# Weights cast by GpSimd's own DMAs, a second place for x, and new order tables in an eight-core encoder layer

## The edit

The weights are no longer loaded by SP and cast by POOL's own arithmetic: POOL issues 15 DMAs from float32 in HBM to bf16 in Wp and Wo, each with a semaphore of its own. The first waits until unit 0 of x has landed, the sixth until unit 1 has, the twelfth until unit 2 has. The factors that the casting of w_out carried go to the copy of V (`ve`, scale 0.5) and to the affine of the LayerNorm (`half`, times 0.25). R is then free at the start and takes x of unit 1 (XR), which SP loads at once. ET is made after the squares of unit 0 on ACT, and after `xn` of unit 0 on DVE. The waits on `s_cast` in the stages are dropped. All tables but SP_ORDER are new, with new banks.

```diff
...
-    rb@4 sc10@6 cv0@1 oa0@2 sc11@6 ob0 oa1@0 sc12@6 ob1 k@4 pv00@5 v@2 gl0@3 pv01@5 gv0@4 oa2@0
...
+    rb@4 cv0@1 cv1@3 sc11@6 pv00@5 oa0@0 sc12@6 ob0 oa1@2 pv01@5 ob1 k@4 sc20@6 gl0@0 gv0@1 v@4
...
 PE_FIRST = (
     "ss0@4 ss1 ss2 ss3",
-    "rb@3 k@0 v@1 gl0@2 gv0@0 gl1@1 gv1@2 gl2@0 gv2@1 gl3@2 gv3@0 ss0@4 ss1 ss2 ss3",
-    "rb@3 k@1 v@2 gl0@0 gv0@1 gl1@2 gv1@3 gl2@0 gv2@1 gl3@2 gv3@3 q0@0 q1@1 ss0@4 q2@2 q3@3 ss1 ga0@0 ga1@1 ss2 "
-    "ga2@2 ga3@3 ss3 gc0@0 gc1@1 gc2@2 gc3@3")
+    "rb@3 k@0 v@1 gl0@2 gv0@5 gl1@6 gv1@7 ss0@4 ss1 ss2 ss3 gl2@0 gv2@1 gl3@2 gv3@5",
+    "rb@3 k@6 v@7 gl0@0 gv0@1 gl1@2 gv1@5 gl2@6 gv2@7 gl3@0 gv3@1 ss0@4 ss1 ss2 ss3 q0@2 q1@5 q2@6 q3@7 "
+    "ga0@0 ga1@1 ga2@2 ga3@5 gc0@0 gc1@1 gc2@2 gc3@3")
 ACT_FIRST = (
-    "sq0 sq1 sq2 sq3",
-    "ke ve gt0 gt1 gt2 gt3 sq0 sq1 sq2 sq3",
-    "ke ve gt0 gt1 gt2 gt3 sink qe0 qe1 sq0 qe2 qe3 sq1 gat0 gat1 sq2 gat2 gat3 sq3 gct0 gct1 gct2 gct3")
+    "sq0 sq1 sq2 sq3 et",
+    "sq0 sq1 sq2 sq3 ke ve gt0 gt1 gt2 gt3",
+    "ke ve sink gt0 sq0 gt1 sq1 gt2 sq2 gt3 sq3 qe0 qe1 qe2 qe3 gat0 gat1 gat2 gat3 gct0 gct1 gct2 gct3")
 DVE_FIRST = (
     "rstd",
-    "xn0 xn1 xn2 xn3 gu0 gu1 gu2 gu3 rstd",
-    "xs xn0 xn1 xn2 xn3 gu0 gu1 gu2 gu3 half gad0 gad1 gad2 rstd gad3 gcd0 gcd1 gcd2 gcd3")
+    "xn0 xn1 xn2 xn3 xs+1 et gu0 gu1 rstd gu2 gu3",
+    "xn0 xn1 xn2 xn3 gu0 gu1 gu2 gu3 half rstd gad0 gad1 gad2 gad3 gcd0 gcd1 gcd2 gcd3")
...
+POOL_FIRST = (
+    "w0 w1 w2 w3 w4 w5 w6 w7 w8 w9 w10",
+    "w11 w12 w13 w14",
+    "")
 SP_FIRST = (
-    "ldt w0 w1 w2 w3 w4 c w5",
-    "ldt w6 w7 w8 w9 w10",
-    "ldt w11 w12 R w13 w14")
+    "ldt ldt+1 c",
+    "",
+    "ldt R")
...
```

The pieces of the code (SP's load, R, PE's wait for weights, ACT's ET, `ve`, `half`, `xs`, `xn`, `gu`, POOL's DMAs):

```diff
...
 
-    first_use = {("k", 0, ()): 1, ("q", 1, (0,)): 6, ("q", 1, (2,)): 7, ("ga", 1, (0,)): 9, ("gc", 1, (0,)): 10,
-                 ("gc", 1, (2,)): 11, ("oa", 0, (0,)): 15}
-    first_use.update({("gl", 0, (c,)): c + 2 for c in range(4)})
+    first_use = {("k", 0, ()): (0,), ("q", 1, (0,)): (5,), ("q", 1, (2,)): (6,), ("ga", 1, (0,)): (7, 8),
...
         dww, id32, identf, Di = late[:, 0:128], late[:, 128:160], late[:, 256:384], late[:, 384:512].bitcast(I32)
 
-        Rf = R[:, :, :, :].rearrange("p a b c -> p (a b c)").bitcast(F32)
-        places = [Rf[:, 0:2048], Rf[:, 2048:4096],
-                  PT[:, :, :, :, :].rearrange("p a b c d -> p (a b c d)").bitcast(F32)[:, 0:2048],
-                  XTOK[:, :, :].rearrange("p a b -> p (a b)"), T1[:, :, :].rearrange("p a b -> p (a b)")]
-
-        def place_of(n):
-
-            return (n % 5, n // 5) if n < 10 else (2 + (n - 10) % 3, 2 + (n - 10) // 3)
-
-        def cast_before(n):
-            return n - 4 if n < 10 else n - 2
+        XR = R[:, :, :, :].rearrange("p a b c -> p (a b c)").bitcast(F32)[:, 0:KC * 512].rearrange("p (k c) -> p k c", k=KC)
+
+        def x_of(u):
+            return XR if u == 1 else XT
...
                         seg, j = divmod(x - 1, per_seg)
-                        released(h, ("rb", x - 1, ()))
-                        h.dma_start(out=XT[:, :, :], in_=xT_d[seg, :, :, 512 * j + 256:512 * j + 768]).then_inc(s_xt, 16)
+                        if x >= 2:
+
+                            released(h, ("rb", 0 if x == 2 else x - 1, ()))
+                        h.dma_start(out=x_of(x)[:, :, :], in_=xT_d[seg, :, :, 512 * j + 256:512 * j + 768]).then_inc(s_xr if x == 1 else s_xt, 16)
                 elif kind == "R":
 
                     for c in range(4):
                         released(h, ("gv", x, (c,)))
                     if x == 1:
 
-                        h.wait_ge(s_cast, 7)
+                        released(h, ("rb", 1, ()))
                     else:
 
                         for c in range(4):
@@ -348,8 +340,6 @@
                     n = 4 * x + ix[0]
                     if n >= 2:
                         h.wait_ge(s_st[n % 2], 16 * (n // 2))
-                    else:
-                        h.wait_ge(s_cast, 15)
                     h.dma_start(out=XTOK[:, n % 2, :], in_=xtok_d[n // 32, 128 * (n % 32):128 * (n % 32) + 128, :]).then_inc(s_xl[n % 2], 16)
                 elif kind == "st":
...
@@ -388,8 +378,8 @@
                 if first_proj.get(x) == stage:
 
                     released(t, ("rb", x, ()))
-                if stage in first_use:
-                    t.wait_ge(s_cast, first_use[stage])
+                for n in first_use.get(stage, ()):
+                    t.wait_ge(s_w[n], 16)
...
@@ -521,38 +511,41 @@
                         released(a, ({"gt": "gv", "gat": "ga", "gct": "gc"}[kind], x, ix))
                 return TH[:, n % 3, :]
 
...
             for kind, x, ix, _ in act_walk:
                 stage = (kind, x, ix)
-                if kind == "sink":
+                if kind == "et":
+                    a.wait_ge(s_df, 1)
+                    a.activation(out=Dabs, in_=Df, func=AF.Abs).then_inc(s_dabs, 1)
+                    for hd in range(8):
...
+                                 in_=P.rearrange("p (a d) -> p a d", a=8), func=AF.Copy, scale=0.5).then_inc(release(("v", x, ())), 1)
                 elif kind == "qe":
...
                     v.wait_ge(s_const["cvec"], 16)
                     v.tensor_scalar(out=cvec[:, 12:20], in0=cvec[:, 4:12], scalar1=0.5, scalar2=None,
+                                    op0=ALU.mult).then_inc(s_half, 1)
+
+                    v.wait_ge(s_half, 1)
+                    v.tensor_scalar(out=cvec[:, 4:12], in0=cvec[:, 4:12], scalar1=0.25, scalar2=None,
...
                 elif kind == "xs":
 
-                    filled(v, last_proj[x - 1])
+                    if x >= 2:
+                        filled(v, last_proj[x - 1])
+                    else:
+                        released(v, ("rb", 0, ()))
                     if x == 1:
...
@@ -722,10 +719,11 @@
                     if ix[0] == 0:
                         if x:
                             v.wait_ge(s_xsh, x + 1)
+                            filled(v, last_proj[x - 1])
                         filled(v, rb)
                     P = PS[use[rb][0]]
...
                         if x == 1:
+                            released(v, ("gv", 0, (3,)))
...
                                 op=ALU.mult).then_inc(s_dg, 1)
 
-            for n in range(15):
-                at, before = place_of(n)
-                g.wait_ge(s_w[at], 16 * (before + 1))
-                if n < 11:
-                    g.tensor_copy(out=Wp[:, :, 256 * n:256 * n + 256],
-                                  in_=places[at].rearrange("p (k c) -> p k c", k=KC)).then_inc(s_cast, 1)
-                else:
-                    g.tensor_scalar(out=Wo[:, 2 * (n - 11):2 * (n - 11) + 2, :].rearrange("p k c -> p (k c)"), in0=places[at],
-                                    scalar1=(0.5 if n < 13 else 0.25), scalar2=None, op0=ALU.mult).then_inc(s_cast, 1)
-
             for kind, x, ix, _ in pool_walk:
-                if kind == "yp":
+                if kind == "w":
+
+
+                    if x == 0:
+                        g.wait_ge(s_xt, 32)
+                    elif x == 5:
+                        g.wait_ge(s_xr, 16)
+                    elif x == 11:
+                        g.wait_ge(s_xt, 48)
+                    if x < 11:
+                        g.dma_start(out=Wp[:, :, 256 * x:256 * x + 256],
+                                    in_=win_d[x, :, :].rearrange("p (k c) -> p k c", k=KC)).then_inc(s_w[x], 16)
+                    else:
+                        g.dma_start(out=Wo[:, 2 * (x - 11):2 * (x - 11) + 2, :],
+                                    in_=wout_d[x - 11, :, :].rearrange("p (k c) -> p k c", k=2)).then_inc(s_w[x], 16)
+                elif kind == "yp":
...
```

More of the change, by code:

```diff
@@ L33 @@
 PE_ORDER = """
[L34 to L38 removed]
+    rb@4 cv0@1 cv1@3 sc11@6 pv00@5 oa0@0 sc12@6 ob0 oa1@2 pv01@5 ob1 k@4 sc20@6 gl0@0 gv0@1 v@4
+    sc21@6 tr0@5 oa2@2 gl1@0 sc22@6 ob2 gv1@1 pv10@5 sb0@4 sc30@6 gl2@0 pv11@5 gv2@1 oa3@2 tr1@5
+    sc31@6 sb1 ob3 sc32@6 gl3@0 gv3@1 cv2@2 pv20@5 cv3@3 sb2 pv21@5 q0@0 sb3 q1@1 tr2@5 ss0@2 q2@3
+    ss1 pv30@5 ga0@0 lnr@1 lnm@3 ss2 q3@4 pv31@5 ss3 ga1@0 ga2@4 sc00+1@6 gc0@2 ga3@0 sc01+1@6 tr3@5
+    gc1@4 sc02+1@6 gc2@0 gc3@2 sc10+1@6
 """
 ACT_ORDER = """
[L41 to L43 removed]
+    gct3-1 ex10 ya0 yb0 ya1 ex11 yb1 ex12 oq0 ke ex20 gt0 oq1 ve mt0 ex21 sq0 sq1 gt1 ex22 gt2 oq2
+    ex30 mt1 ex31 ex32 oq3 gt3 ya2 yb2 ya3 yb3 qe0 qe1 mt2 sq2 qe2 sq3 gat0 ta0 qe3 ta1 gat1 ex00+1
+    gat2 gct0 gat3 mt3 ex01+1 ta2 gct1 ex02+1 gct2 ta3
 """
 DVE_ORDER = """
[L46 to L49 removed]
+    xs y3-1 gcd2-1 mu01 mu02 gcd3-1 xn0 xn1 pd00 xn2 xn3 pd01 mu10 od0 ma00 mu11 ma01 mu12 od1 of0
+    gu0 mu20 of1 mu21 mu22 gu1 pd10 od2 ma10 pd11 ma11 gu2 mu30 of2 mu31 od3 mu32 gu3 of3 pd20 ma20
+    pd21 ma21 lnd pd30 ma30 gad0 td0 td1 rstd y0 gad1 pd31 y1 ma31 gad2 td2 gad3 gcd0 td3 y2 gcd1
+    mu00+1
 """
 POOL_ORDER = """
[L52 removed]
+    z3-1 yp0 yp1 op0 op1 op2 op3 yp2 yp3 z0 z1 z2
 """
```

87 lines of the change are left out of this document (35 added, 52 removed).

## The computation

```python
h = rms_norm(x, norm_g)
proj = h @ w_in                       # 1024 x 2816
q, k, v, g_attn, u_conv, g_conv = jnp.split(proj, SPLITS, axis=-1)
attn = windowed_gqa(q, k, v, sink)    # 8 query, 2 kv heads of 64; |t-s| <= 128; bias -m_h|t-s|; sink logit
conv = conformer_conv(u_conv, ...)    # GLU, depthwise conv of width 31, LayerNorm, swish
mix = jnp.concatenate([attn * jax.nn.silu(g_attn), conv * jax.nn.silu(g_conv)], axis=-1)
x = x + mix @ w_out                   # 1024 x 1024
y = rms_norm(x, final_g)
```

## Where the time went without the edit

| | us |
|---|---|
| median of 3 runs (lowest, highest) | 1361.59 (1361.27, 1364.2) |
| the profiled execution, its own time | 1361.91 |
| its span on the slowest core, core 0 | 1360.4 |
| spans of the eight cores | 1354.0 to 1360.4 |
| busy on core 0: PE, DVE, ACT, POOL | 1194.4, 892.8, 700.6, 231.1 |
| mean granted PE clock, by core | 0.972 to 0.974 |

### One profiled run, no edit

One profiled execution on the slowest core, in us unless ns is written; L12 is line 12 of the kernel. 1 busy time (PEld: TensorE's weight loads), 2 busy tenths in 40 slices (PEclk: granted clock), 3 DMA queues, 4 the chain that ended last, 5 costly groups with the idle time before them and its releaser, 6 DMA issues.

```text
span 1360.4 us, 28636 instructions; the slowest of 8 cores (1354.0 to 1360.4 us)
## 1 busy us (share of the span) xinstructions
PE 1194.4 (88%) x9599; PEld 594.8 (44%) x9744; DVE 892.8 (66%) x1773; ACT 700.6 (52%) x1029; POOL 231.1 (17%) x283
## 2 busy tenths in 40 slices
PE   1676899999999999999999999999999999999744
PEld 0332444444444544444444444444444445444321
DVE  6324577676858586776858586776768585866652
ACT  3213464555555464655556554745555555646431
POOL 5333011111211111111112111111112111111120
PEclk9888899999999999999999999999999999999968
DMA  8653233434241434434341424334342414324212
GB/s 259 226 158 93 79 82 125 128 125 128 75 134 47 170 82 143 109 125 129 103 133 59 151 61 155 98 130 123 125 129 90 126 49 162 81 94 98 84 41 93
DMA packets 77470, 156.47 MB, mean 115 GB/s; under 512 B 7440, under 2 KB 42512, under 8 KB 75408
## 3 DMA queue, kind: packets, MB, share of 16 engines
q1 hardware_dynamic: 77328, 154.63, 37.4%
HBM read 85.66 MB, written 33.55 MB: 88 GB/s over the span
## 4 chain that ended last, share of the span: by engine, by line
PE 72%; DVE 11%; issue 7%; ACT 7%; POOL 1%; DMA 1%; DVEq 0%; ACTq 0%; POOLq 0%; SPq 0%
PE ps L372 28%; PE ps L506 16%; PE ps L423 7%; PE ps L473 6%; PE ps L453 3%; PE ps L442 3%; PE ps L380 3%; PE ps L414 2%; ACT sb_TH L644 2%; DVE sb_XN L728 2%; ACT sb_T L646 2%; DVE sb_SGC L739 1%; DVE sb_T L813 1%; ACT sb_PT L599 1%; PE ps L401 1%
## 5 line engine op out<-in xcount | busy, mean ns | idle before, releaser
L372 PE MATMUL ps<-sb_XN,sb_Wp 128*128 128x512 bf16 x2165 | 514.5, 383 | 40.2 <-DVE sb_SGA L739 19.4
L372 PEld LDWEIGHTS ps<-sb_XN,sb_Wp 128*128 128x128 bf16 x2248 | 208.8, 98 | 280.7 <-issue 52.7
L599 ACT ACTIVATE sb_PT<-ps 128x1024 bf16<-128x1024 f32 x188 | 191.8, 1020 | 90.0 <-PE ps L442 85.7
L506 PE MATMUL ps<-sb_Wo,sb_MTA 128*128 128x512 bf16 x465 | 127.2, 387 | 45.7 <-DVE sb_SGC L739 24.9
L757 DVE SCALAR_TENSOR_TENSOR sb_HB<-sb_TH,ps 128x512 bf16<-128x512 f32 x68 | 46.6, 686 | 153.8 <-PE ps L372 149.9
L883 POOL TENSOR_TENSOR sb_MTC<-sb_T,sb_SGC 128x512 bf16<-128x512 f32 x64 | 74.2, 1159 | 402.1 <-DVE sb_T L825 402.1
L762 DVE TENSOR_TENSOR sb_PT<-sb_PT,sb_ET 128x1024 bf16<-128x1024 bf16 x192 | 130.9, 688 | 10.4 <-ACT sb_PT L599 10.2
L506 PE MATMUL ps<-sb_Wo,sb_MTC 128*128 128x512 bf16 x512 | 133.9, 385 | 0.0
L832 DVE TENSOR_TENSOR sb_XTOK<-ps,sb_XTOK 128x1024 f32<-128x1024 f32 x64 | 78.2, 1221 | 78.4 <-PE ps L506 73.6
L651 ACT ACTIVATE sb_TH<-sb_XTOK 128x1024 bf16<-128x1024 f32 x64 | 67.5, 1055 | 116.5 <-DVE sb_XTOK L832 116.5
L473 PE MATMUL ps<-sb_R,sb_DG 128*32 128x512 bf16 x2048 | 123.4, 383 | 1.5 <-DVE sb_XTOK L832 1.5
(11 more groups left out here) (90 smaller groups left out, 1454.4 us busy)
## 6 DMA issues: line engine op xcount, KB each, us to landing
sb_R<-sb_HB SPq DMA_DIRECT2D x256, 135.0 KB, 3.1
sb_XT<-xT SPq DMA_DIRECT2D x16, 2048.0 KB, 9.8
sb_XTOK<-xtok SPq DMA_DIRECT2D x64, 512.0 KB, 3.6
y<-sb_XTOK SPq DMA_DIRECT2D x64, 512.0 KB, 3.1
sb_R<-w_in SPq DMA_DIRECT2D x4, 1024.0 KB, 15.2
sb_PT<-w_in SPq DMA_DIRECT2D x3, 1024.0 KB, 17.6
sb_XT<-xT SPq DMA_DIRECT2D x2, 1024.0 KB, 9.2
sb_XTOK<-w_in SPq DMA_DIRECT2D x2, 1024.0 KB, 20.1
```

Of the source, the lines that this page charges most:

```text
L372: m = t.matmul(P, lhsT=Wp[:, kc, c0:c0 + 128], rhs=XN[:, kc, x0:x0 + 512], start=(kc == 0), stop=(kc == KC - 1))
L506: m = t.matmul(PS[b + half], lhsT=MT[:, kc % 4, i * 128:(i + 1) * 128], rhs=Wo[:, kc, half * 512:half * 512 + 512], start=(kc == 0), stop= ...
L599: a.activation(out=PT[:, i % 2, kb, :, :], in_=PSA[:, b:b + 2, :], func=AF.Exp, scale=0.125, bias=kbias[:, kcol:kcol + 1] if edge else 0.0 ...
```

## Measured

The kernel now needs 3.7% less time.

| | before | changed |
|---|---|---|
| median us (lowest) | 1361.98 (1361.27) | 1312.85 (1309.62) |
| span of the profiled execution | 1360.4, core 0 | 1307.7, core 6 |
| the last gc3 of unit 1 ends | 130.5 | 108.95 |
| a middle period | 75.38 | 73.36 |

Ratio of the times 0.9629, interval 0.9603 to 0.9654: faster by 3.7%, 49 us by the medians. One of the four runs of the changed kernel took 1496 us with one die at a clock of 0.84, and is left out of the ratio. The forecast was 1294, with 1284 to 1322 as its range: the time lies in the range, 19 above the forecast and above the 1286 to 1304 that the forecast gave its likeliest case.

What follows compares the result with a forecast made beforehand. PE's work bounds the middle and chains between engines bound the head and end. Gains 5.4 + 20.8 + 0 + 2 + 31.5 + 7.5 = 67.2 us take 1361.9 to 1294.7, forecast as 1294, range 1284 to 1322.

Steps and rivals of the forecast that it cites:

- likeliest case: Whole kernel: all terms come as summed, 1294 us, own range 1286 to 1304; chance 0.60.
- A: Head: weights issued by POOL land late, gc3 of unit 1 some 25 us later, 1320 us; chance 0.12.
- B: Middle periods: waits only move, to ga3, gc1 and gc2; period stays near 75, 1325 us; chance 0.15.
- signs: Trace marks: k near 32, gc3 near 104, periods 73.1 without gaps over 0.5, clock 1.00, weights in time.
- 1. Head to k of unit 0: Start to k of unit 0: earlier squares and a quiet inverse root, k at 31.7, gain 5.4 us.
- such a clash: Head: POOL writing DMAs while DVE works; nothing added by the row, a few us once by the rule.
- 2. k of unit 0 to gc3 of unit 1: Units 0 and 1: 72.5 us instead of 93.3, from inverse root's place, gc2's banks and squares; gain 20.8.
- 3. The weights: Head: pieces land 5 us per MB, hidden by the projections of units 0 and 1; nothing added.
- 4. Period 0: First period, gc3 to gc3: 70 us instead of 72.0, gain 2, bounds 0 and 7.
- 5. The middle: 14 middle periods: gaps ahead of oa0 and the last gc go, 2.25 us each, gain 31.5.
- C: Middle: PE's granted clock falls, slower than before; at 0.81 the time is 1530 us; chance 0.06.
- 6. The last stage: Last window: shorter td0-to-z3 chain, shorter queue, earlier reload; gain 7.5 us, bounds 2 and 11.

Runs made afterwards that it cites:

- tighter head: Changed kernel with early distance factors, first scores between ga and gc, and squares' sums, inverse root and rb reordered in the first lists: 1302.46 us, ratio 0.9563.
- e6: Changed kernel with the first scores, exp and mu put between ga and gc of the last first list: 1304.95 us, ratio 0.9582.
- e9: Kernel before with gcd3 ahead of xn0, gad3 ahead of y1, and cv1 (with ya1, yb1) ahead of oa0: 1323.14 us, ratio 0.9715.

## Review

### Why the prediction was right, and where its numbers were not

Direction and range held. The forecast of the likeliest case, 1286 to 1304, did not: the time lies in the stated range because that had been widened to 1322 for A and B, and B did not come and A only in waits of about 1 us on four cores. So the hit is in good part luck. Of the signs, the clock and the missing gaps came as stated and the middle period nearly (73.36 for 73.1); gc3 of unit 1 did not end near 104 (108.95), and not every piece landed before its stage. The sum was 67.2 and the spans give 52.7; term by term, on the slowest core of each:

**1. Head to k of unit 0: 5.4 forecast, 3.2 measured.** The inverse root is quiet as forecast (3.7 us against 3.3), the start-up of ACT is 1.28 against 1.3 allowed. x landed at 16.4 on the core that counts, 1.6 later than in the trace of before, where POOL's and SP's transfers behind it were others; on the other cores k starts at 31.5 to 32.9, around the forecast of 31.7. The core that was slowest before was also the last of its eight to start k: by the medians of the eight cores k of unit 0 comes 2.5 us earlier (35.0 to 32.5), and gc3 of unit 1 ends 19.4 earlier. POOL wrote the six later pieces beside the inverse root in 0.87 us each, no longer than the first five, and one instruction of DVE took 0.64 there instead of 0.23, so the few us that I mentioned for such a clash did not come.

**2. k of unit 0 to gc3 of unit 1: 72.5 forecast, 75.0 measured** (33.98 to 108.95). The first part, 29.1, came at 29.4. The second came at 45.6 instead of 43.4: I costed v and q behind the waits at full clock, and v took 2.9 us instead of 1.8, the four q 8.2 instead of 6.9. That the order of the lists carries most of this gain is shown by the run with the old lists, 14 us, of which part is a wait for weights.

**3. The weights: 0 forecast, 0 measured on the slowest core, 0.5 to 1.5 on four others, and never with the room I gave.** I let the pieces land one after another, 5 us apart, the fourth at 35 and the fifth at 40. In the tighter head they are there at 46.7 and 51.2, and the changed kernel wants them at 49.7 and 53.1. Six more pieces are issued from 22.8 on, and the pieces under way seem to share the DMA engines: the mean over all eleven is (73.4 - 17.0) / 11 = 5.1 us each, yet the early ones come late. As the changed kernel issues them 1.2 later than the tighter one, its cover on this core was 1 to 2 us, not 8, an estimate from the other kernel's landings; on the four cores that start k 1 to 2.5 us earlier it was gone. For the last pieces the room was there: the eleventh lands at 73 and is wanted at 105. Rival A had the right mechanism for the first pieces, at a small price.

**4. Period 0: a gain of 2 forecast, a loss of 2.9 measured** (72.0 to 74.9). This is the one term with the wrong sign. From gc3 of unit 1 to k I forecast 15.4 and it took 17.95, and from k to the next gc3 55 and it took 57.0. The 15.4 were the 13.1 of the kernel before and 2.3 more, about what cv1 and pv00 take at full clock, and no more waiting. But PE's waits up to k add up to 7.1 us, where they were 5.2, and cv0 with cv1 take 2.3 more than cv0 alone did, for 1.8. The low clock by itself is not new here. The kernel before had it too, in the 13.1 that I built on: rb took 2.0, cv0 3.0 and k 2.9, at a granted clock of 0.56 from 134.80 to 140.30 and 0.52 in k:

```profile
134.80 2.07 PE L380 MATMUL ps<-sb_RSC,sb_SEL 128*128 128x128 f32 x8
...
137.34 3.03 PE L473 MATMUL ps<-sb_R,sb_DG 128*32 128x512 bf16 x32
...
142.93 0.51 PE L442 MATMUL ps<-sb_QT,sb_KT 64*128 64x512 bf16 x2 [2.23 <-ACT sb_PT L599]
143.77 3.02 PE L372 MATMUL ps<-sb_XN,sb_Wp 128*128 128x512 bf16 x7 [0.33 <-DVE sb_PT L762]
```

With these scores between ga and gc, as in every other period, 6.4 us come off (e6). By its rows these are the three waits of 1.3 to 1.5 us and some 2.6 us that rb, cv0 and cv1 gain at full clock; no run parts the two.

**5. The middle: 31.5 forecast, 29.4 measured**, from gc3 to gc3 over the 14 periods (1055.4 to 1026.0; 14 times the difference of two usual periods is 28.3, and some periods before are longer than 75.38). Both gaps went, and in e9, which has the old order but for three moves, the period fell by 75.38 - 72.85 = 2.53, a little more than the 2.45 I counted. But the new order costs PE 0.51 us a period in longer stages, a cost that I didn't look for. As to the cause, I blamed the two xn ahead of gcd3. That step was wrong: it is worth 0.3 us a period. z3 on POOL holds gcd3, and what ended the wait is cv1 on PE ahead of oa0, as the runs with one and with both show. My layout of the new order had cv1 in it, so the number came out right for a reason I had not named. Neither rival B (waits that move) nor C (a falling clock) came: the clock is 1.00 with PE busy for all but 0.03 of 73.36 us. By the Trainium skill, "TensorE: Matmul & The Clock Gate", section "Part 1: The HAM clock gate", it would be held to 13/16 there; the trace still doesn't agree.

**6. The last stage: 7.5 forecast, 4.7 measured.** From gc3's end to oa0 of the last window 64.7 instead of 66.3: 1.7, where I had 5.5. A wait of od for its reload (2.27 us on DVE, at 1233.9) stands where the shorter queue should have given room; that it took it is read from the rows, not tested. Behind oa0 it is 33.1 instead of 36.2: 3.0, where I had 1.7. The reload itself holds the last tiles as before: 4.81 us in the changed kernel, 4.80 in the earlier trace rows:

```profile
1292.96 1.22 DVE L831 TENSOR_TENSOR sb_XTOK<-ps,sb_XTOK 128x1024 f32<-128x1024 f32 x1 [4.81 <-DMA sb_XTOK<-xtok]
```

With the terms 1 and 2 at 4.7 too much in all, 3 at none, 4 at 4.9, 5 at 2.1 and 6 at 2.8, the 14.5 us between the two sums are accounted for.

### What to carry to other kernels

A wait names the instruction that ended it, not the chain: before a stage is moved, ask what the releasing instruction itself waits for (here a reader on a third engine), and try the one move alone. Where such a chain can't be shortened, put work of the waiting engine ahead of the wait. In a lead-in period, count what each stall does to the clock of the stages behind it; and when transfers share the engines, look at when the first ones land and not at the mean, core by core: a core that starts earlier has less cover. Letting only those start that are wanted first may help; it was not tried here.

### What was not expected of the hardware

- PE's stages take 0.1 us more when a stage with another tile shape follows (v 1.88 against 1.78, rb 1.09 or 0.99 against 0.89). Two orders of the same work, both without a gap, differ by 0.51 us in 73.
- x (two loads of 1 MB at the start) lands between 14.2 and 16.4 us by core and run. That spread is larger than the 1.3 us that the late factors were about.
- While the weights are cast under way the DMA engines are busy all the time (share 1.03 over the first 60 us, where SP's loads had 0.82), and the load of unit 2 takes 17.9 us there, where such a load took 9.8 in the median before. The 186 GB/s of that stretch beside the 255 of before are no lower rate: the page counts such a DMA by the 512 KB that it writes, though it reads 1 MB (the page's HBM read is 85.66 MB in both kernels). About eight pieces land in that stretch, at 5.1 us each, and their other half MB each adds some 70 GB/s, an estimate, which brings it back to about 255.
